# A mixer computed by causal blocks of 512 tokens, in one pipelined phase

### What is the reference?

```python
def hybrid_mixer(u, ...):                       # u = rmsnorm(h), (B, 2048, 1024)
    z = u @ w_in                                # (1024, 2560): x_lru | gate | q | k | v, 512 columns each
    xc = causal_depthwise_conv(x_lru, conv_w, conv_b)            # width 4
    y_lru = rg_lru(xc, w_rg, b_rg, w_ig, b_ig, lam) * gelu(gate) # a scan over tokens
    y_att = dilated_attention(q * 64**-0.5, k, v, rel_bias)      # 8 heads of 64
    y = concatenate([rmsnorm(y_lru, g_lru), rmsnorm(y_att, g_attn)])
    return y @ w_out

def dilated_attention(q, k, v, rel_bias):
    # (window, dilation) = (128, 1), (512, 4), (2048, 16): each query sees t, t-d, t-2d, ... back to
    # `window`, with a bias by distance. The three outputs are weighted by their softmax
    # denominators, so that y = sum of the three numerators / sum of the three denominators
    ...

def layer(h):
    h = h + hybrid_mixer(rmsnorm(h))
    h = h + peer_ffn(rmsnorm(h))    # top 16 of 16384 one-neuron experts for each of 8 heads; the two
                                    # tables (16384 x 1024 each, float32) are used whole, in bf16
    h = h + sigmoid(rmsnorm(h) @ w_gate) * (p @ w_ple)
    return rmsnorm(h, g_final)
```

### Which lines change?

The four phases of the mixer become one. Tokens go through it in 4 blocks of 512. Attention of a block is a list of units, each a pair of heads and 512 columns of scores for each head: 16 units for the first block, 20 for each other, 76 in all (kinds n0, n1 for dilation 1, m0, m1 for dilation 4, f for dilation 16, which has 16 pieces of 32 queries per head). VectorE adds the bias in PSUM, in place, and the numerators and denominators of all units of a pair of heads are summed in two PSUM banks (4 and 5), read once. A table says which piece of the norm, the projections, the RG-LRU, the group norms and the output projection of the next, this or the last block goes beside each unit; 22 slots before the first unit and 14 after the last hold what has no unit beside it. These pieces share PSUM banks 6 and 7. Values are projected once, stored to DRAM and loaded again in two strided orders for dilations 4 and 16. w_in comes as 5 pieces of 512 columns, cast on the first pass, stored as bf16, and loaded again for each further block. ScalarE's square roots and sigmoids in the mixer become Ln, Exp and Tanh. All 64 table pieces are cast one by one behind scores of units 0 to 63, and the wait for them moves to shortly before the first expert. u of the second norm goes through DRAM to three tiles of 512 tokens. The diff, cut to its core:

```diff
+    NEXT_BLOCK = {
+        -2: ("square1 0",),
+        -1: ("square1 1", "scale1 0"),
+        0: ("turn1 0", "square1 2", "scale1 1"),
+        1: ("turn1 1", "square1 3", "scale1 2"),
+        2: ("turn1 2", "scale1 3"),
+        3: ("turn1 3",),
+        4: ("x_chunk 0", "x_chunk 1"),
+        5: ("gate_chunk 0", "gate_chunk 1", "conv 0"),
+        6: ("values 0", "conv 1"),
+        7: ("values 1",),
+        8: ("lru_gates 0", "values 2", "lru_decay 0"),
+        9: ("values 3", "x_chunk 2", "lru_beta 0", "x_chunk 3"),
+        10: ("lru_scan 0", "conv 2"),
+        11: ("gate_chunk 2", "conv 3", "gate_chunk 3"),
+        12: ("keys 0",),
+        13: ("lru_gates 1", "keys 1", "lru_decay 1"),
+        14: ("keys 2", "lru_beta 1"),
+        15: ("keys 3", "lru_scan 1"),
+        17: ("queries 0",),
+        18: ("queries 1", "queries 2"),
+        19: ("queries 3",),
+    }
+    THIS_BLOCK = {
+        1: ("group_square 0", "group_sum 0", "group_rstd 0"),
+        2: ("group_scale 0",),
+    }
+    LAST_BLOCK = {
+        0: ("group_square 1", "group_sum 1", "group_rstd 1"),
+        1: ("group_scale 1",),
+        3: ("out 0", "out 1"),
+        4: ("out 2", "square2 0"),
+        5: ("out 3", "scale2 0"),
+        6: ("out 4", "turn2 0", "square2 1"),
+        7: ("out 5", "scale2 1"),
+        8: ("out 6", "turn2 1", "square2 2"),
+        9: ("out 7", "scale2 2"),
+        10: ("turn2 2", "square2 3"),
+        11: ("scale2 3",),
+        12: ("turn2 3",),
+    }
+
+    def side(b, s):
+
+        for table, t in ((LAST_BLOCK, b - 1), (THIS_BLOCK, b), (NEXT_BLOCK, b + 1)):
+            if 0 <= t < 4:
+                for base in table:
+                    if (base >= 0 or b < 0) and slot_of(b, base) == s:
+                        for name in table[base]:
+                            kind, j = name.split()
+                            yield t, kind, int(j)
+        if b + 2 < 4 and s - slots(b)[-1] - 1 in NEXT_BLOCK:
+            for name in NEXT_BLOCK[s - slots(b)[-1] - 1]:
+                kind, j = name.split()
+                yield b + 2, kind, int(j)
+
...
+    UNITS = [(b, c, kind) for b in range(4) for c in range(4)
+             for kind in (("n0", "n1", "m0", "f") if b == 0 else ("n0", "n1", "m0", "m1", "f"))]
+
...
+    def next_unit(b, s):
+        if b == -1:
+            return 0 if s == 19 else None
+        n = unit_at(b, s)
+        return None if n is None or n + 1 >= len(UNITS) else n + 1
+
+    def segments(b, kind):
+
+        t0 = 512 * b
+        if kind == "n0":
+            yield (t0, 1, 128), (0, 1, 256), 128
+            if b > 0:
+                yield (t0 - 128, 1, 128), (0, 1, 128), 0
+            yield (t0 + 128, 1, 128), (128, 1, 128), 384
+        elif kind == "n1":
+            yield (t0 + 256, 1, 128), (256, 1, 256), 128
+            yield (t0 + 128, 1, 128), (256, 1, 128), 0
+            yield (t0 + 384, 1, 128), (384, 1, 128), 384
+        elif kind == "f":
+            for r in range(16):
+                yield (r, 16, 32 * (b + 1)), (r, 16, 32), 32 * r
+        elif b == 0:
+            for r in range(4):
+                yield (r, 4, 128), (r, 4, 128), 128 * r
+        else:
+            for r in range(2 * int(kind[1]), 2 * int(kind[1]) + 2):
+                yield (t0 - 512 + r, 4, 128), (r, 4, 128), 256 * (r % 2)
+                yield (t0 + r, 4, 128), (r, 4, 128), 256 * (r % 2) + 128
+
...
-        def load_chunk(q):
-            if 3 <= q < 11:
-                e.wait_ge(s_lps, 16 * ((q - 3) // 2) + 4 * ((q - 3) % 2) + 4)
-            elif q >= 11:
-                e.wait_ge(s_pps, 20 * ((q - 11) // 3) + (4, 8, 20)[(q - 11) % 3])
-            col = chunk_cols[q]
-            e.dma_start(out=wsl[q % 3][:], in_=w_in_src[:, :, col:col + 128]).then_inc(s_wsl[q % 3], 16)
-
-
-        def cast_tables(n0, n1):
-            for n in range(n0, n1):
-                dst, src = ((ub_d, peer_ut_d), (vb_d, peer_v_d))[n % 2]
-                a = 4 * (n // 2)
-                e.dma_start(out=dst[a:a + 4].rearrange("i p x -> (i p) x"),
-                            in_=src[a:a + 4].rearrange("i p x -> (i p) x")).then_inc(s_tab, 16)
-
+        def cast_table(n):
+            dst, src = ((ub_d, peer_ut_d), (vb_d, peer_v_d))[n % 2]
+            a = 4 * (n // 2)
+            e.dma_start(out=dst[a:a + 4].rearrange("i p x -> (i p) x"),
+                        in_=src[a:a + 4].rearrange("i p x -> (i p) x")).then_inc(s_tab, 16)
+
+        def load_first_w(q):
+            if q >= 2:
+                wait_w_free(e, q)
+            e.dma_start(out=wr[:, 4 * (q % 2):4 * (q % 2) + 4, :, :].rearrange("p a k c -> p (a k c)"),
+                        in_=w_in_d[q]).then_inc(s_wf[q % 2], 16)
+
+        load_first_w(0)
         e.memset(ones_f[:], 1.0).then_inc(s_ones, 1)
         e.memset(ones_b[:], 1.0).then_inc(s_ones, 1)
-        phase_end(e, 1)
+        e.memset(hist[:], 0.0).then_inc(s_ones, 1)
+        e.memset(carry[:], 0.0).then_inc(s_ones, 1)
+        load_first_w(1)
         e.dma_start(out=wrg[:], in_=wrg_d).then_inc(s_wgl, 16)
         e.dma_start(out=wig[:], in_=wig_d).then_inc(s_wgl, 16)
...
+        for n in range(CAST_M):
+            e.wait_ge(s_S, n + 1)
+            cast_table(n)
...
+            if g == -4:
+                for n in range(CAST_M + 26, 64):
+                    cast_table(n)
+                e.wait_ge(s_tab, 16 * 64)
+                load_v(0)
+                load_v(1)
+                for z in range(NUT):
+                    load_u(z)
...
+        def chunk(t, kind, j, q, slot, full, copied):
+
+            bk = x_bank(t, kind, j)
+            qq = 5 * t + q
+            wait_w(e, qq)
+            e.wait_ge(s_uT, 4 * t + 4)
+            take(bk, copied, 4 * t + j + 1)
+            for k in range(8):
+                ins = e.matmul(bank(bk), lhsT=wr[:, 4 * (qq % 2) + slot, k, :], rhs=uT[:, k, :],
+                               start=(k == 0), stop=(k == 7))
+            ins.then_inc(full, 1)
+
+        def values_tile(t, j):
+            bk = x_bank(t, "values", j)
+            qq = 5 * t + 1
+            wait_w(e, qq)
+            e.wait_ge(s_uT, 4 * t + 4)
+            take(bk, s_V1, 4 * t + j + 1)
+            for k in range(8):
+                ins = e.matmul(bank(bk), lhsT=uT[:, k, j * 128:(j + 1) * 128],
+                               rhs=wr[:, 4 * (qq % 2):4 * (qq % 2) + 4, k, :], start=(k == 0), stop=(k == 7))
+            ins.then_inc(s_pv, 1)
+
...
+        def scores(n):
+            b, c, kind = UNITS[n]
+            e.wait_ge(s_Q, 4 * b + c + 1)
+            e.wait_ge(s_K, 4 * b + c + 1)
+            if n >= 2:
+                e.wait_ge(s_pT, n - 1)
+            for (k0, kd, kn), (q0, qd, qn), col in segments(b, kind):
+                for hh in range(2):
+                    p0 = 64 * hh
+                    ins = e.matmul(bank(2 * (n % 2) + hh)[0:kn, col:col + qn],
+                                   lhsT=KT[p0:p0 + 64, c, k0:k0 + kd * (kn - 1) + 1:kd],
+                                   rhs=QT[p0:p0 + 64, c, q0:q0 + qd * (qn - 1) + 1:qd], start=True, stop=True)
+            ins.then_inc(s_S, 1)
+
+        def values(n):
+            b, c, kind = UNITS[n]
+            m = 4 * b + c
+            e.wait_ge(s_pT, n + 1)
+            e.wait_ge(s_ones, 4)
+            if kind == "n0":
+                e.wait_ge(s_V1, 4 * b + 4)
+                if m > 0:
+                    e.wait_ge(s_yatt, m)
+            elif kind == "m0":
+                e.wait_ge(s_V4, 16 * (b + 1))
+            elif kind == "f":
+                e.wait_ge(s_V16, 16 * (b + 1))
+            first = kind == "n0"
+            pieces = list(segments(b, kind))
+            for x, ((k0, kd, kn), (q0, qd, qn), col) in enumerate(pieces):
+                if kd == 1:
+                    vt_ = V1[:, (k0 // 128) % NV1, :]
+                elif kd == 4:
+                    vt_ = V4[:, (k0 // 512) % 3, k0 % 4, :]
+                else:
+                    vt_ = V16[:, k0, :]
+                last = kind == "f" and x == len(pieces) - 1
+                for hh in range(2):
+                    p0 = 64 * hh
+                    q_ = slice(q0, q0 + qd * (qn - 1) + 1, qd)
+                    e.matmul(bank(4)[p0:p0 + 64, q_], lhsT=vt_[0:kn, c * 128 + p0:c * 128 + p0 + 64],
+                             rhs=pT[n % 2][0:kn, hh, col:col + qn], start=(first and x == 0), stop=last)
+                    ins = e.matmul(bank(5)[p0:p0 + 64, q_], lhsT=ones_b[0:kn, 0:64],
+                                   rhs=pT[n % 2][0:kn, hh, col:col + qn], start=(first and x == 0), stop=last)
+            ins.then_inc(s_PV, 1)
+
+        e.wait_ge(s_ident, 16)
+        for b in range(-1, 5):
+            for s in slots(b):
+                n = next_unit(b, s)
+                if n is not None:
+                    scores(n)
+                for t, kind, j in side(b, s):
+                    if kind == "turn1":
+                        if t > 0 and j == 0:
+                            e.wait_ge(s_pq, 4 * t)
```

(229 more changed lines are left out.)

807 lines of the change are left out of this document (379 added, 428 removed).

### What does the profiler show before the change?

The page is one execution under the profiler, slowest core; times in us unless marked ns, Lnnn a source line. Parts: engine busy times, 40 slices in busy tenths (PEclk is TensorE's granted clock), DMA queues, the critical chain, the costliest instruction groups (busy, mean ns, idle before and its releaser), DMA issues.

```text
span 3974.3 us, 48963 instructions; the slowest of 8 cores (3953.9 to 3974.3 us)
## 1 busy us (share of the span) xinstructions
PE 2857.4 (72%) x15600; PEld 1437.5 (36%) x15600; DVE 2304.2 (58%) x5127; ACT 1119.4 (28%) x1666; POOL 374.4 (9%) x503
## 2 busy tenths in 40 slices
PE   2323376763354238988899988999888999999555
PEld 1111243432122224444445444445444444444222
DVE  3243166675138996788846888846887742222234
ACT  4333132332121233223322223322133321111155
POOL 1000110100001001100111100011101011111000
PEclk9666675766687558999999999999999999999777
DMA  6992997610754117655569555569546566656422
GB/s 122 108 108 35 114 116 93 84 36 3 145 180 48 53 74 157 162 173 183 190 201 221 146 173 190 177 204 219 157 160 194 172 208 227 204 180 195 118 79 78
DMA packets 325737, 565.21 MB, mean 142 GB/s; under 512 B 98288, under 2 KB 232048, under 8 KB 315248
## 3 DMA queue, kind: packets, MB, share of 16 engines
q0 software_dynamic: 166032, 363.63, 42.1%
q1 hardware_dynamic: 159456, 198.45, 15.5%
HBM read 564.91 MB, written 159.38 MB: 182 GB/s over the span
## 4 chain that ended last, share of the span: by engine, by line
PE 57%; DVE 17%; issue 10%; another core or an unknown queue 6%; ACT 5%; DMA 4%; DVEq 1%; ACTq 0%; POOL 0%; SPq 0%; POOLq 0%
PE psall L680 19%; PE psall L692 19%; PE psall L595 3%; PE psall L669 2%; PE psall L638 2%; PE psall L737 2%; DMA wsl<-w_in 2%; DVE ohB L1154 2%; PE psall L524 2%; PE psall L620 2%; DVE ohB L1159 1%; PE psall L548 1%; DVE tS L1019 1%; ACT gstage L878 1%
## 5 line engine op out<-in xcount | busy, mean ns | idle before, releaser
L680 PE MATMUL psall<-uT,ut 128*128 128x512 bf16 x4096 | 952.8, 387 | 20.8 <-ACT hg L885 20.8
L692 PE MATMUL psall<-vt,act 128*128 128x512 bf16 x4096 | 925.2, 379 | 0.0
L680 PEld LDWEIGHTS psall<-uT,ut 128*128 128x128 bf16 x4096 | 403.7, 100 | 502.3 <-issue 58.4
L692 PEld LDWEIGHTS psall<-vt,act 128*128 128x128 bf16 x4096 | 400.8, 98 | 483.2
L885 ACT ACTIVATE hg<-psall 128x1024 bf16<-128x1024 f32 x256 | 261.9, 1023 | 1042.8 <-PE psall L680 1042.7
L1184 DVE TENSOR_TENSOR yacc<-yacc,psall 128x1024 f32<-128x1024 f32 x256 | 312.3, 1220 | 310.3 <-PE psall L692 310.0
L1170 DVE TENSOR_TENSOR act<-hg,gld 128x1024 bf16<-128x1024 bf16 x256 | 176.6, 690 | 486.3 <-ACT hg L885 484.5
L669 PE MATMUL psall<-ohA,ohB 128*128 128x128 bf16 x2048 | 225.4, 253 | 248.5 <-DVE ohB L1159 174.0
L878 ACT CAST gstage<-psall 128x512 bf16<-128x512 f32 x512 | 276.7, 588 | 411.8 <-PE psall L669 411.5
L453 POOL DMA_DIRECT2D ut<-u_bf x256 | 181.7, 710 | 1684.6 <-PE psall L680 1684.6
L669 PEld LDWEIGHTS psall<-ohA,ohB 128*128 128x128 bf16 x2048 | 180.3, 153 | 314.1 <-issue 297.9
(11 more groups left out here) (148 smaller groups left out, 3082.0 us busy)
## 6 DMA issues: line engine op xcount, KB each, us to landing
vt<-v_bf POOLq DMA_DIRECT2D x64, 2048.0 KB, 11.5
ut<-u_bf POOLq DMA_DIRECT2D x256, 512.0 KB, 4.6
gates<-gstage SPq DMA_DIRECT2D x64, 1024.0 KB, 4.9
gld<-gates SPq DMA_DIRECT2D x64, 1024.0 KB, 8.1
u_bf<-peer_ut POOLq DMA_DIRECT2D x32, 1024.0 KB, 53.9
v_bf<-peer_v POOLq DMA_DIRECT2D x32, 1024.0 KB, 53.6
wq<-peer_wq POOLq DMA_DIRECT2D x64, 256.0 KB, 5.4
xin<-x SPq DMA_DIRECT2D x16, 512.0 KB, 3.8
```

The lines of the kernel that those rows point to most:

```text
L680: ins = e.matmul(bank(i2), lhsT=ut[z % NUT][:, i2, k, :], rhs=uT[:, k, b * 512:(b + 1) * 512], start=(k == 0), stop=(k == 7))
L692: ins = e.matmul(bank(2 + 4 * (tt % 2) + hf), lhsT=act[u % 2][:, i, tt * 128:(tt + 1) * 128], rhs=vt[u % 2][:, i, hf * 512:(hf + 1) * 512] ...
```

### How fast was the old version?

| | before |
|---|---|
| time, median of 3 runs | 4292.27 us (4148.45 to 4346.24) |
| the profiled execution's own time | 3975.91 us |
| its span, slowest core (8 cores) | 3974.3 us (3953.9 to 3974.3) |
| busy TensorE / VectorE / ScalarE / GpSimd | 72% / 58% / 28% / 9% |
| DMA, mean | 142 GB/s |

### Faster or slower?

New time over old: 0.9631, so faster.

| | before | after |
|---|---|---|
| time, median | 4052.18 us (10 runs, 3972.27 to 4346.24) | 3830.93 us (9 runs, 3826.22 to 3968.5) |
| ratio after / before | | 0.9631, 95% interval 0.9617 to 0.9645 |
| the profiled execution's own time | 3975.91 us | 3823.02 us |
| its span | 3974.3 us | 3821.3 us |

The kernel became faster by 3.7%. The median that was known ahead, 4292.27 us, was of three executions that all fell in a slower state of the chip; the ratio compares fast executions alone, and those of the kernel before lie near 3975 us. The spans differ by 153 us, and that is what there is to explain.

The account below looks back on a forecast made before the run. Barriers, queued loads and round trips between engines, not work, were taken to bound the mixer. Prologue 140, units 585 and epilogue 45 us made 770 in place of 1155; 385 us off the measured median gave 3900 us, between 3640 and 4040.

Parts of the forecast that it names:

- the direction: Whole kernel: chances of 0.93 for faster by over 2%, 0.04 within 2%, 0.03 slower.
- the range: Whole kernel: between 3640 and 4040 us.
- the saving: Mixer: 770 us in place of 1155, a saving of 385 us; lead-in, experts and last phase keep the same work, 2820 us.
- Work of the engines: Mixer: VectorE some 340 us, ScalarE about 310 us, TensorE near 570 us, the longest.
- 770 was forecast: Mixer: prologue about 140 us, 76 units 585 us, epilogue 45 us.
- 7.7 forecast: Mixer's units: 7.7 us each, 585 us for 76.
- only slow its own loads: Casts in the mixer: nothing there waits for a cast, and they only slow the mixer's own loads; no size given.
- 640 us of DMA for the casts: Floor set by the casts: 64 at about 10 us of all DMA engines each, about 640 us.
- 152.5 us of waits for w_in chunks: Old RG-LRU stretch, 322 us: TensorE waits 152.5 us for w_in chunks queued behind table casts; the change removes those waits.
- the point forecast: Whole kernel: the saving of 385 us, taken from the measured median, gives about 3900 us.

### Why the direction and the range held, and the saving did not

- **Main cause of the measured outcome.** The new order of the mixer removes 266 us (with no cast beside it, the old mixer ends at 970 us and the new one at 704), but its loads and stores then run beside table casts, and that costs it 304 us where it cost the old mixer 185. What is left is 1155 to 1008 us. That the casts are the cost was shown by taking all of them out of the new mixer, which then ended at 704 us with the same work in it.
- **How the casts do it is only in part settled.** With each cast issued only when the last had landed, the mixer's work ended at about 776 us with all its own bytes, and the kernel took 3746.5 us in place of 3830.93. The own transfers landed sooner (a residual row after 15.0 us in place of 22.7), and VectorE waited 9.7 us for these rows in place of 118. But 44 casts instead of 64 were then issued before the last scores. Two accounts remain: single transfers that wait behind several casts, and DMA work of more than a unit's own time beside each unit (9.9 us for a cast and some 2 us for the unit's own transfers, against 7.2 us for a unit with no casts in the mixer). Leaving out 15 loads of 1 MB in the mixer saved 30 to 38 us, nearer to what the second account gives (15.7 MB at 3.13 us, 49 us) than to the waits that the first counts (80 to 120 us).
- **Work of the engines: right for two of three.** The forecast was some 340 us for VectorE and 310 for ScalarE in the mixer; the profile sums to 346 and 300. TensorE was put at 570 us and took 465. With the casts away the mixer took 704 us where 770 was forecast: prologue, 76 units at 7.2 us (7.7 forecast), epilogue.
- **The step that failed: the casts "only slow its own loads", at no price.** With the casts beside them the units took 842 us from the first scores to the last, 11.2 us each and not 7.7. The prediction had counted 640 us of DMA for the casts and then let nothing wait for it, since no instruction of the mixer waits for a cast. But the mixer waits for its own transfers. A residual row took 22.7 us to land and 4.0 us without casts; its store took 36.2 us and 3.0 us. The buffers are few: three for residual rows with four rows in a block, so that the load of the fourth row stands behind the store of the first, 66 to 72 us for the two in each of the first three blocks; two for input rows. Of the forecast saving of 385 us, 147 came.
- **A sign of the price stood in the trace of before.** There the RG-LRU stretch had 152.5 us of waits for w_in chunks of 256 KB that took 37.7 us each. The prediction took this for a fault of the queue that they shared with the casts and dropped it with the queue. In the new mixer the loads are issued from SyncE and not behind the casts, and those of weights, bias, input and residual rows still took 22.7 to 37.8 us at the median. By the Trainium skill ("DMA: Bandwidth & Descriptors", section "Queues, rings and completion order") each DMA engine takes turns between the queue rows that have work, a packet at a time. The trace agrees only in part: an own transfer is slowed and not stopped by the other queue, but more so the more casts are in flight (15.0 us for a residual row with one in flight, 37 us with about two).
- **A DMA share of 0.93 doesn't tell how full the path is.** Casts with nothing beside them came every 9.6 us with one in flight, at a share of 0.66, and every 9.9 us in a lot of 64, at a share of 0.99: the share rose by half and the rate didn't. So the share of 0.93 in the change's units is no measure of the work done, and the 0.88 of the run with one cast at a time is no proof of room. The GB/s (144 and 162) mislead too, as they leave out what a cast reads. What does compare is the number of pieces and MB moved at one price (9.9 us for a cast, 3.13 us for 1 MB of the mixer's own): the estimate is 735 us of DMA work in the change's 748 us and 623 in the 619 us that the mixer took with one cast at a time.
- **Where the casts stand matters little while they collide with something.** With 26 of them moved to the lead-in of the choice, the mixer ended 110 us earlier and the lead-in took 94 us more, as its query weights came after 16.0 us in place of 5.2; the kernel took 3821.1 us.
- **Reloading w_in for each block** is a small part: without the 15 loads of 1 MB the kernel took about 3792 us, 38 us less.
- **Why the point forecast still came near: luck.** 3900 us was 4292 less 385, rounded; the time that the ratio rests on is near 3975 us. From 3975 the same saving would have given about 3590 us, and a range as wide around it would have ended near 3730, below the measured 3830.93. A base that was some 317 us high hid a saving that was some 240 us too large, so the direction was forecast soundly, and the nearness of the number and the range owe their success to the base.
- **Left open.** One cast at a time leaves some 150 us in which the mixer is done and casts run on to the barrier; the same pacing carried on into the lead-in was not tried. Nor was a run with several casts in flight but fewer beside each unit, which would tell the two accounts apart, nor a fourth buffer for residual rows, so how much of the 304 us is that one pair is known only from the chain of waits.

### What carries over to other kernels?

A background transfer that nothing waits for still has a price: look for the foreground transfers that stand in series (a store that frees the buffer of the next load), take their time to landing beside the background traffic from the trace, and put it in the sum. Put the DMA work that goes beside a unit against the unit's own time as well. Pace the background transfers before you move them elsewhere: one wait on the last one's semaphore brought 84 us, moving 26 of 64 nothing clear of the noise (3821.1 against 3830.93 us). With this wait the transfers also set their own rate, and the work beside them can run ahead. When phases are merged and their engine waits vanish, ask which resource each phase left idle in turn; here it was the DMA engines, which the second half of the old attention used at a share of 0.31, and they no longer rest.

### What did the runs show of the hardware?

- A table cast (2 MB of float32 read, 1 MB of bf16 written, both in DRAM) with nothing of weight beside it took nearly the same time whatever was in flight: 9.6 us from one to the next with one in flight (each landed after 9.1 us), 9.9 us in a lot of 64. The busy share of the 16 DMA engines was 0.66 and 0.99. All 8 cores ran the same program beside each other.
- The engine time put down to a cast beside the mixer also grew with the number in flight: 8.9 us of all 16 engines each between 157 and 905 us of the change (72.2%, 61 issued, 2.2 in flight on average), 7.4 us with one in flight (58.6% of 743 us, 59 issued). Shares of engine time can't be added up as if they were work.
- A transfer issued from SyncE on its own queue is slowed by traffic on GpSimd's queue. 512 KB of residual rows took 4.0 us at the median with no casts in the mixer and 15.0 us with one cast at a time. In the change, by issue and landing times, six such loads with on average less than half a cast beside them took 8.8 us at the median, and six with about two took 37 us.
- TensorE's mean granted clock in the units was 0.70 beside the casts and 0.80 without them, where it was busy 47% and 71% of the time; the busy time hardly changed (354 us for 3212 matmuls and 351 us for 3312).
